# Hybrid attention and delta-rule layer: a small convolution, one turned tile and the value transposes at other places of the order

## The diff under test

Three items of the order move, and the loads follow them.

- The convolution of the queries (4 taps over 8 heads on DVE) was one piece in the projections, after slot 20. It becomes four pieces, one tap each, at the head of tiles 1 to 4 of the branches. The gating of the queries comes one tile later each, and the load over their raw values waits for them.
- `turn_x(0)` goes from the head of tile 0 to the head of tile 1, ahead of `turn_x(1)`.
- The value transposes `vtr` of features 2 and 3 go between the key sums, and so do the loads of these values between those of the keys.

```diff
-            if n == 2 * H + KA:
-                convolve_queries()
...
-        if t == NT // 2:
+        if 0 < t <= CONV:
+            delta += [[("conv_q", t - 1)]]
+        if t == NT // 2 + 1:
             delta += [[("gate_queries",)]]
-        if t == NT // 2 + 1:
+        if t == NT // 2 + 2:
             delta += [[("own_queries",)]]
...
-        delta += [one("turn_x") + both("vt", now, t) + both("kt", now, t) + both("at", t == LAST, t),
+        first = [("turn_x", 0)] if t == 1 else []
+        delta += [first + (one("turn_x") if t else []) + both("vt", now, t) + both("kt", now, t) + both("at", t == LAST, t),
...
-    head = [[("row",), ("q_norm",)]] + [[("vtr", f, g)] for f in range(KA) for g in range(3)]
-    head += [[("qT",)]] + [[("ksq", f)] + [("ksum", f, s) for s in S] for f in range(KA)]
+    values = lambda f: [[("vtr", f, g)] for g in range(3)]
+    keys = lambda f: [[("ksq", f)] + [("ksum", f, s) for s in S]]
+    head = [[("row",), ("q_norm",)]] + values(0) + values(1) + [[("qT",)]] + keys(0) + values(2) + keys(1) + values(3)
+    head += keys(2) + keys(3)
...
                 sp.dma_start(kT[:, f], dram["ka"][f]).then_inc(k_in[f], 16)
+                if f in (1, 2):
+                    load_values(sp, f + 1)
...
         load_keys()
-        load_values(sp, 2)
-        load_values(sp, 3)
...
         saves.wait_outputs(sp, ("za", "zb", "ga", "gb"))
+        sp.wait_ge(saves.qb_conved, CONV)
         sp.dma_start(zb[:].rearrange("p h d -> p (h d)"), dram["zb"]).then_inc(gates_loaded, 16)
...
+        def convolve_queries(k):
+
+            if k == 0:
+                saves.wait_read(dve, ("qb", H - 1))
+            for f in range(H):
+                src, w = raw_q[:, f, HALO - CONV + 1 + k:HALO - CONV + 1 + k + P], cw[:, k, f:f + 1]
+                if k == 0:
+                    last = nc.vector.tensor_scalar(yq[:, f], src, w, None, ALU.mult)
+                else:
+                    if f == 0:
+                        dve.wait_ge(saves.qb_conved, k)
+                    last = nc.vector.scalar_tensor_tensor(yq[:, f], src, w, yq[:, f], ALU.mult, ALU.add)
+            last.then_inc(saves.qb_conved, 1)
...
         def q_norm():
+            act.wait_ge(made, 2)
             nc.scalar.activation(aq_square, qa[:], ACT.Square).then_inc(aq_step, 1)
```

More of the change, by code:

```diff
@@ L903, in eliminate @@
             nc.vector.tensor_tensor(below, below, product_of, ALU.subtract).then_inc(solved, 1)
[L905 to L917, removed]
         decay_begin()
@@ L1009, with branches @@
 JOBS_BY_DVE = ("row", "vtr", "qT", "vt", "Y5", "Z", "ZT", "at", "logit", "band", "ya")
-def branches(nc, keep, place, banks, saves, consts, decay, own_decay, yq, hidden, qa, gdn_norm_w, rel_bias, table, q_norm_w, k_norm_w, dram, gT, oT, last_w):
+def branches(nc, keep, place, banks, saves, consts, decay, own_decay, raw_q, cw, yq, hidden, qa, gdn_norm_w, rel_bias, table, q_norm_w, k_norm_w, dram, gT, oT, last_w):
     whole, neg_here, to_end, norm_k, inv_k, out_weight = decay
@@ L1571, in gate_a @@
                                     ALU.mult).then_inc(read_dve, 1)
-        walk({"ya": gate_a, "own_queries": own_queries, "turn_x": turn_x, "vt": values, "at": own_decays, "KS": right_sides,
+        walk({"ya": gate_a, "own_queries": own_queries, "conv_q": convolve_queries, "turn_x": turn_x, "vt": values, "at": own_decays, "KS": right_sides,
               "SKV": keep_state, "outputs": outputs, "out_norm": out_norm, "row": bias_row, "vtr": keep_values, "q_norm": q_norm,
@@ L1858, in hybrid_layer @@
         branch, early_loads, read = branches(
-            nc, keep, place, turned, saves, consts, decay, own_decay, yq, score, qa, gdn_norm_w, rel_bias, band_tab, q_norm_w,
+            nc, keep, place, turned, saves, consts, decay, own_decay, raw_q, project_space.cw, yq, score, qa, gdn_norm_w, rel_bias, band_tab, q_norm_w,
             k_norm_w, dram, place["gT"], place["oT"], last_w)
```

## The computation

```python
h = rms_norm(x, norm_w)
p = h @ w_in                                   # all projections
(qa, ka, va, za, qi, ki, wi, qb, kb, vb, zb, bb, ab, ga, gb) = split_columns(p)

# branch a: sparse attention on the top 256 keys that an indexer picks
ya = sparse_attention(rms_norm(qa), rms_norm(ka), va, qi, ki, wi, rel_bias)
ya = (ya * silu(za)) @ w_proj_a

# branch b: depthwise causal convolution of 4 taps, then the gated delta rule
qkv = silu(conv(concat([qb, kb, vb]), conv_w))
# A per chunk, Tm = (I + A)^-1, u = Tm v, w = Tm k, state S carried from chunk to chunk
o_b = gated_delta_rule(l2_norm(q), l2_norm(k), v, g, beta)
yb = (rms_norm(o_b) * silu(zb)) @ w_proj_b

out = x + (sigmoid(ga) * ya + sigmoid(gb) * yb) @ w_out
```

## Baseline

| what | before |
|---|---|
| time, median of 2 runs | 681.03 us (680.55 to 681.52) |
| the profiled execution, its own time | 678.88 us |
| its span on the slowest core | 677.3 us |
| PE, DVE, ACT, POOL busy | 612.6, 447.5, 303.0, 142.4 us |
| 430 to 450 us: PE, DVE busy; DMA share | 20.00, 12.40 us; 0.94 |
| 450 to 461 us | 6.95, 0.45 us; 0.46 |
| 461 to 483 us | 17.75, 16.48 us; 0.55 |
| 483 to 496 us | 9.40, 0.15 us; 0.96 |
| 496 to 520 us | 20.59, 18.51 us; 0.39 |
| granted clock in these five stretches | 1.00, 1.00, 0.69, 0.87, 0.93 |

### Profiler output for the unedited kernel

The page is one execution under the profiler, slowest core; times in us unless marked ns, Lnnn a source line. Parts: engine busy times, 40 slices in busy tenths (PEclk is TensorE's granted clock), DMA queues, the critical chain, the costliest instruction groups (busy, mean ns, idle before and its releaser), DMA issues.

```text
span 677.3 us, 11214 instructions; the slowest of 8 cores (663.1 to 677.3 us)
## 1 busy us (share of the span) xinstructions
PE 612.6 (90%) x4469; PEld 553.1 (82%) x4469; DVE 447.5 (66%) x710; ACT 303.0 (45%) x631; POOL 142.4 (21%) x103
## 2 busy tenths in 40 slices
PE   2569897999998999999999999995889899999887
PEld 1459696999997999999999999994667788888643
DVE  2940744278675769999999999916358755656510
ACT  5633722446685465212344233322772766463500
POOL 0342034333322122222233322400003000000000
PEclk9999897999998999999999999996988989999999
DMA  8954059445646555379444534676654441394900
GB/s 222 242 47 107 3 141 254 128 137 162 188 148 192 179 192 167 110 134 298 136 135 137 158 107 137 217 228 205 131 136 102 103 102 37 78 324 158 366 7 31
DMA packets 138854, 103.03 MB, mean 152 GB/s; under 512 B 38316, under 2 KB 127260, under 8 KB 138732
## 3 DMA queue, kind: packets, MB, share of 16 engines
q1 hardware_dynamic: 121540, 82.04, 44.7%
q10 hardware_dynamic: 17264, 20.29, 8.6%
HBM read 80.04 MB, written 22.00 MB: 151 GB/s over the span
## 4 chain that ended last, share of the span: by engine, by line
PE 73%; issue 7%; DMA 6%; ACT 6%; DVE 4%; POOL 2%; SPq 1%; ACTq 0%; DVEq 0%; POOLq 0%
PE bank L97 15%; PE bank L88 11%; PE bank L89 11%; PE bank L90 11%; PE bank L1257 3%; DMA own_raw<-in_w_in 3%; PE bank L1306 2%; PE bank L649 2%; PE bank L1221 2%; PE bank L1286 2%; PE bank L1299 2%; DMA U_dram<-early_free 2%; DMA xt<-in_x_hist 2%; PE bank L1385 2%; PE bank L1363 1%
## 5 line engine op out<-in xcount | busy, mean ns | idle before, releaser
L88 PE MATMUL bank<-h_high,w_high 128*128 128x352 f32 (+3 forms) x600 | 197.5, 329 | 4.9 <-DVE h_low L232 4.9
L89 PE MATMUL bank<-h_low,w_high 128*128 128x352 f32 (+3 forms) x600 | 193.5, 323 | 0.0
L90 PE MATMUL bank<-h_high,w_low 128*128 128x352 f32 (+3 forms) x600 | 193.1, 322 | 0.0
L88 PEld LDWEIGHTS bank<-h_high,w_high 128*128 128x128 f32 (+1 forms) x600 | 112.8, 188 | 5.9 <-ACT h_high L215 5.3
L89 PEld LDWEIGHTS bank<-h_low,w_high 128*128 128x128 f32 (+1 forms) x600 | 112.5, 187 | 0.6
L90 PEld LDWEIGHTS bank<-h_high,w_low 128*128 128x128 f32 (+1 forms) x600 | 112.5, 188 | 0.2
L857 DVE SCALAR_TENSOR_TENSOR early_free<-early_free,cw 128x1040 f32<-128x1040 f32 x48 | 74.9, 1560 | 29.9 <-ACT early_free L736 28.8
L552 POOL CAST w_high<-w_raw 128x1024 fp32r<-128x1024 f32 x24 | 26.9, 1120 | 243.1 <-PE bank L90 235.8
L699 ACT ACTIVATE early_free<-bank 128x352 f32<-128x352 f32 (+3 forms) x77 | 31.5, 451 | 98.6 <-PE bank L90 89.7
L97 PE MATMUL bank<-own_raw,h_own 128*128 128x256 f32 x256 | 61.0, 393 | 4.9 <-DMA own_raw<-in_w_in 4.9
L554 POOL TENSOR_TENSOR w_low<-w_raw,w_high 128x1024 fp32r<-128x1024 f32 x24 | 63.6, 2650 | 2.0
(11 more groups left out here) (221 smaller groups left out, 963.7 us busy)
## 6 DMA issues: line engine op xcount, KB each, us to landing
own_raw<-in_w_in SPq DMA_DIRECT2D x22, 1024.0 KB, 7.6
w_raw<-in_w_in SPq DMA_DIRECT2D x24, 512.0 KB, 8.0
y_dram<-early_free ACTq DMA_DIRECT2D x16, 576.0 KB, 3.9
branch_space<-y_dram SPq DMA_DIRECT2D x18, 512.0 KB, 5.7
early_free<-grow_dram SPq DMA_DIRECT2D x8, 576.0 KB, 7.7
U_dram<-early_free ACTq DMA_DIRECT2D x8, 576.0 KB, 6.1
branch_space<-U_dram SPq DMA_DIRECT2D x8, 512.0 KB, 7.7
branch_space<-in_w_proj_b SPq DMA_DIRECT2D x2, 2048.0 KB, 12.1
```

The lines of the kernel that those rows point to most:

```text
L88: nc.tensor.matmul(out, w_high, x_high, start=(k == 0), stop=False)
L89: nc.tensor.matmul(out, w_high, x_low, start=False, stop=False)
L90: last = nc.tensor.matmul(out, w_low, x_high, start=False, stop=(k == len(ws) - 1))
```

## Timing with the edit

The edit cost 1.8% of the run time.

The changed kernel took 698.50 us (median of 11 runs, 693.93 to 762.59), beside 684.66 us for the kernel before (median of 10 runs, 680.55 to 690.65). The ratio is 1.0182, with a 95% interval of 1.0131 to 1.0233: slower by 1.3 to 2.3%, about 12 us.

A forecast was written before the change was run, and what follows sets the result against it. After the projections, loads rather than TensorE were taken to bound the kernel. Later loads 3.5 us, taps 1 and later work drawn forward -1 summed to +3.5 us, giving 684.5 us, range 678 to 689.

The forecast's parts named there:

- I count 1 us of it on the path: Convolution taps on DVE before tiles 1 to 4: of 6.7 us plus about 2.2 us, 1 us delays the kernel.
- The taps' own durations: Four convolution parts on DVE: 24 * 0.28 = 6.7 us, plus about 2.2 us of first taps.
- The late loads of tile 2: X blocks of tile 2: load issue moves to about 482, arrival to about 499.5, a net of 3.5 us later.
- The 9 us: Key sums, state and Y6 products and steps between them, now ahead of the last value transposes: about 9 us in all.
- The 5.5 us: Turning the first inverse tile later gives TensorE back up to 5.5 us that it waited behind DVE.
- The delay reaches the end: From tile 2 TensorE is busy almost without a break, so the 3.5 us carries through, less about 1 us.
- the sum: Whole kernel: 3.5 us of later loads + 1 of taps - 1 of work drawn forward = +3.5 us.
- The rival of the prediction: TensorE keeps full clock in 461 to 483, value transposes no later, loads overlap: about 3 us won, 678 us.

## Looking back

### Why the prediction was wrong

The forecast was 684.5 us with a range of 678 to 689, from +3.5 us over 681.03. The ratio puts the change at about +12 us. The branches alone grew by 15.5 us: from the start of a core's branches to its end, the mean of the eight cores in one profiled execution rose from 220.4 to 235.9 us. This is the branch time below, and the turn of a tile is DVE's transpose of that tile's X blocks, counted from the same start. A tap is one of the four parts of the convolution, eight operations of DVE.

**The main cause is the convolution of the queries on DVE in the tiles.** With the convolution in one piece in the projections again (and the gating back at its tile), and all else of the change kept, the branch time fell from 235.9 to 227.4 us, and the ratio to before from 1.0182 to 1.0102. With the convolution's spread alone put into the kernel before, the branch time of cores 0 to 3 rose from 220.0 to 233.9 us. With the order of the value transposes taken back and the convolution left, nothing was won (237.9 us). Of the 8.5 us, 6.8 are the taps themselves: a kernel with empty groups in their place took 229.1 us. This split holds for the places of the changed kernel; with the taps at the places of before the branch time was 239.2 us. The other 7.0 of the 15.5 us remain without the spread convolution, with the new order of the value transposes and the later turn of tile 0; the later turn alone gave 222.9 us, which the spread between cores (218.4 to 231.0) does not tell from 220.4.

Point by point:

- **"I count 1 us of it on the path": wrong, and the step that failed most.** The prediction took the taps as 24 * 0.28 + 2.2 us of DVE time spread over tiles that mostly wait. That holds for the first two, which stand in DVE's idle times of 3.79 and 15.09 us: the turn of tile 2 came at 43.6 us, and at 44.1 us with empty groups in place of the taps. The third stands ahead of the turn of tile 3, at a place where DVE is on the chain of waits. It costs its full time: with empty groups in place of the taps the way from tile 2's turn to tile 3's was 23.6 us, with the taps 28.9. The fourth does the same at tile 4 (16.5 and 19.3 us); about 1 us of the two is given back later. So the two put about 8 us on the path at the turn of tile 4, where the prediction had 1 us for all four. A turn that waits for DVE delays all that follows, and there is little slack behind it: from the turn of tile 3 to that of tile 4 TensorE was idle for 0.2 of 19.3 us.
- **The taps' own durations: mis-sized.** The third took 5.46 us and not 2.2 on all eight cores, because GpSimd adds the band at that moment. The places of the four groups had moved this addition there; with the places of before, where no addition of GpSimd runs beside it, the same tap took 2.18 us on all eight. The four took 11.5 us together, where the prediction had 6.7 + 2.2 = 8.9 us.
- **The late loads of tile 2: right mechanism, wrong size.** The prediction had 9 us of work ahead of the last value transposes less 5.5 us given back, so X blocks 3.5 us later. With the order and the later turn alone they came 9.2 us later (47.0 beside 37.8 us), and with the order alone 10.6; in the whole change they came 5.8 us later (43.6 us), as its added groups move the value transposes forward again. The 9 us were only a little short: with the order alone, the last value transposes were copied 32.7 us after the start of the branches on the mean, before 21.8. With the later turn added it was 31.4 us, so 1.3 us were given back at most. The loads took the same from there in all these kernels: the turn of tile 2 came 15.6 to 16.0 us behind that copy. The 5.5 us were not there to give: with the later turn alone tile 2's turn came no earlier (38.6 us), as TensorE then waited 4.1 us for DVE's copies of values and 3.2 us for the load of the next values instead (one core; on another this load took 13.3 us of waiting).
- **"The delay reaches the end": right, with a loss.** With the order and the later turn alone, of the 9.2 us 7.0 reached the end; 2.4 were returned between tiles 2 and 3. Issuing tile 2's loads first took 4.6 us off the whole change.
- **What was not in the sum: the parts overlap.** The order alone costs 7.9 us of branch time and the convolution alone 13.9, but both with the turn 15.5. Tile 3's turn needs the X blocks of tile 2, the key sums and then the tap. In the kernel with the convolution's spread alone the chain of waits between the two turns goes through the key sums and the tap, and not through the loads, so a delay of the loads can hide there (read from one core's chain, not tested by itself): with the convolution, tile 3's turn came at 71.2 to 72.5 us whether tile 2's came at 39.9 or at 43.6.
- **The rival of the prediction, that TensorE keeps its clock and the loads overlap:** on the slowest core the granted clock from 461 to 483 us was 0.77 and not 0.69, and from 496 to 520 us, where TensorE was now busy for 14.04 us and not 20.59, it was 0.74 and not 0.93. On the mean of the eight cores it was 0.81 before and 0.79 after, from the start of the branches to the turn of tile 2. No time was won.
- **The clock was not in the sum either.** Of the 15.5 us, 9.0 are idle time of TensorE (26.3 and 35.3 us) and 6.5 are its busy time (194.1 and 200.6 us), at a mean granted clock of 0.945 and 0.915. How much of the lower clock follows from the new waits was not separated. It is not what makes the taps cost: beside the kernel with empty groups, 5.6 of their 6.8 us are idle time and 1.2 are busy time.

### What to carry to other kernels

An operation that stands in an engine's idle time costs nothing, as the convolution at its old place here; cut in pieces and put at the heads of stages, each piece has to find its own idle time. So look at the row just ahead of every place and ask whether that engine is what the others wait for there. A group put into a list that paces other work moves that work too, here into a collision; try the empty group and the piece apart. And a stage's loads that wait for a buffer of another branch are delayed by everything that is put ahead of that buffer's last reader, so issue what does not need the buffer first.

### What the runs showed of the hardware

**VectorE's small operations are held up by GpSimd.** Durations of the taps on one core of the changed kernel, 24 alike operations with two inputs in SBUF (xcount: ns minimum/median/maximum, first and last start):

```profile
L1416 DVE SCALAR_TENSOR_TENSOR yq<-raw_q,cw,yq x24: 341/348/819, 487.4 to 550.4; 128x128 f32<-128x128 f32 x24
```

Eight of them, those of the third tap, ran under GpSimd's additions on every core of the four kernels that have them at that place, and took 5.46 us together instead of 2.18; the additions too took longer, 5.88 us beside 5.52 us in the kernel with empty groups:

```profile
525.42 5.88 POOL L1185 TENSOR_TENSOR branch_space<-score,branch_space 128x256 f32<-128x256 f32 x8 [2.98 <-DVE branch_space L1533]
```

The first tap shows it more strongly. In the kernel before, one of its eight operations took 4,645 ns, while a GpSimd select of 4.61 us ran; two others took 1,130 and 2,700 ns, beside a cast of 1.08 us and a subtraction of 2.52 us on GpSimd. In the changed kernel, with GpSimd idle, all eight took 266 to 269 ns:

```profile
L912 DVE TENSOR_SCALAR yq<-raw_q,cw x8: 267/314/4645, 424.8 to 433.7; 128x128 f32<-128x128 f32 x8
```

```profile
424.94 4.61 POOL L585 TENSOR_SCALAR_AFFINE_SELECT early_free<-early_free 72x4096 f32<-72x4096 f32 x1 [11.70 <-DVE early_free L903]
```

```profile
L1412 DVE TENSOR_SCALAR yq<-raw_q,cw x8: 266/268/269, 467.6 to 469.0; 128x128 f32<-128x128 f32 x8
```

The Trainium skill, page "SBUF — State Buffer", section "Who interferes with whom", says that VectorE and GpSimd share a port pair, that an operation of VectorE with two SBUF inputs contends with a GpSimd operation that reads SBUF, that one with at most one such input outside the two-port modes does not, and that `tensor_scalar` can enter these modes. The trace agrees: the taps (two SBUF inputs) were drawn out, the `tensor_scalar` was blocked for as long as the select ran, and in the kernel with empty groups VectorE's operations on PSUM banks and its transpose (1.24 us) ran at their usual times while the same additions of GpSimd went on.

So the old place of the convolution was a poor one by the operation's own time (9.15 + 6.65 = 15.8 us, where 1.64 + 6.65 = 8.3 would do) and a free one by the time of the kernel, as DVE idled 18.04 us behind it: with the convolution taken out of there, the branches began at 449.7 us on the mean of the cores, beside 449.5.

**A short delay can go with a lower TensorE clock.** One tap of 1.63 us before the work of tile 1 went with a granted clock of 0.50 (the 1.2 GHz level) and products of 3.12 us on one core, where 1.00 (the 2.4 GHz level) and 1.79 us were measured without it. Up to the turn of tile 2 the mean granted clock was 0.73 over the eight cores (0.70 to 0.76), beside 0.78 (0.75 to 0.85). The Trainium skill, page "TensorE: Matmul & The Clock Gate", section "What's actually happening", says that the throttled state is the default and that activity releases it. The trace fits that: on that core TensorE was busy for 2.62 of the 5 us in which the tap ran, and for 3.22 of the 5 us at the same place of the kernel without it. That the tap is the cause rests on one execution of each kernel.
